# Modulation of an eight-core hybrid trunk: from one-column matmuls to VectorE products with running sums

### What does this kernel compute?

```python
def hybrid_layer(x, c, w_ada, b_ada, ...):          # x (8, 2048, 1024), c (8, 1024), w_ada (1024, 6144)
    mod = jax.nn.silu(c) @ w_ada + b_ada
    shift_m, scale_m, gate_m, shift_f, scale_f, gate_f = jnp.split(mod, 6, axis=-1)

    h = rmsnorm(x, g_mix_pre) * (1.0 + scale_m[:, None]) + shift_m[:, None]
    z = h @ w_in                                     # q, k, v, forget, pool, conv, gate columns
...
    br_a = forgetting_attention(q, k, v, fl + b_f)
    br_b = pool_mixer(pu, w_pool, pool_scale)
    br_c = short_conv(ch, cb, cc, conv_w)
    gates = jax.nn.sigmoid(gl).reshape(b, s, N_BRANCH, d)
...
    merged = gates[:, :, 0] * (br_a @ wa) + gates[:, :, 1] * (br_b @ wb) + gates[:, :, 2] * (br_c @ wc)
    y = merged @ w_out
    x = x + gate_m[:, None] * rmsnorm(y, g_mix_post)

    h2 = rmsnorm(x, g_ff_pre) * (1.0 + scale_f[:, None]) + shift_f[:, None]
    y2 = jnp.square(jax.nn.relu(h2 @ w_ff1)) @ w_ff2
    return x + gate_f[:, None] * rmsnorm(y2, g_ff_post)
```

### What does the change do?

Silu(c) is spread as a row over all 128 partitions, and w_ada comes transposed (the host lays it out, with the output column on the partition and its 1024 weights in a row). One scalar_tensor_tensor of VectorE multiplies 128 such rows by silu(c) and sums along each into one column of the modulation; 96 of them replace the 24 x 32 matmuls. The first 16 run at the start, with the eight products of tile 0 of x put between the second and the third group. The others run beside the gates, from unit 2 to unit 28 of 32: 48 in layer 0 (its remaining groups and the first four of layer 1), and 32 in layer 1. Their weights alternate between two slots of X, so tiles 0 and 1 of x for the residual are loaded after the last of them. At the start, tile 1 of x follows the landing of the v weights, tile 2 that of k, and tile 3 that of q.

```diff
@@ -112,7 +112,21 @@
 
 STEPS = [(g, h, j) for g in range(NT) for h in range(8) for j in range(4 * g + 4)]
 HEAD_END = {g * 8 + h: n for n, (g, h, j) in enumerate(STEPS) if j == 4 * g + 3}
-MODS = [(0, g) for g in range(4, 12)] + [(1, g) for g in range(12)]
+
+
+START_MODS = [(0, g) for g in (2, 3, 0, 1)]
+GATE_MODS = ([(0, g) for g in range(4, 12)] + [(1, g) for g in range(4)], [(1, g) for g in range(4, 12)])
+GATE_UNITS = (2, 29)
+
+
+def mods_beside(l, u):
+
+    n = 4 * len(GATE_MODS[l])
+    first, span = GATE_UNITS[0], GATE_UNITS[1] - GATE_UNITS[0]
+    lo, hi = (max(0, min(span, v - first)) * n // span for v in (u, u + 1))
+    return list(range(lo, hi))
+
+
 
 
 def qkv_items(t):
...
@@ -120,35 +134,25 @@
             [("q", t, c) for c in range(4)])
 
 
-def fill_items(l, part):
+def fill_items(part):
 
     if part < 2:
-        items = qkv_items(2 + part)
-        mods = ((5, 7, 10, 12), (5, 6, 7, 10, 11, 12))[part]
-        first = 4 * part
-    else:
-        items, mods, first = [], (), 10
-        for s in range(8):
-            items += [("p2", s // 4, s % 4, n) for n in range(4)]
-            items.append(("pool", s // 4, s % 4))
-        mods = (1, 5, 10, 12, 16, 20, 25, 27, 31, 36)
-    if l > 0:
-        return items
-    out = []
-    for i, item in enumerate(items):
-        out.append(item)
-        out += [("mod", first + m) for m, after in enumerate(mods) if after == i]
-    return out
-
-
-COST = {"v": 8, "k": 8, "q": 8, "p2": 8, "cum": 1, "pool": 1, "mod": 16}
...
@@ -243,10 +247,10 @@
 def build_nc():
     nc = bass.Bass("TRN2", target_bir_lowering=False, dynamic_dma_scratch_size=8192)
     xT_d = nc.dram_tensor("xT", [NT, 128, KD, TT], F32, kind="ExternalInput").ap()
-    cT_d = nc.dram_tensor("cT", [128, KD], F32, kind="ExternalInput").ap()
+    c_d = nc.dram_tensor("c", [1, D], F32, kind="ExternalInput").ap()
     vecs_d = nc.dram_tensor("vecs", [DEPTH, 128, NV], F32, kind="ExternalInput").ap()
     cons_d = nc.dram_tensor("cons", [128, NCON_D], F32, kind="ExternalInput").ap()
-    w_ada_d = nc.dram_tensor("w_ada", [DEPTH, D, 6 * D], F32, kind="ExternalInput").ap()
+    w_ada_d = nc.dram_tensor("w_ada", [DEPTH, 12, 128, 4, D], F32, kind="ExternalInput").ap()
     w_in_d = nc.dram_tensor("w_in", [DEPTH, D, IN_COLS], F32, kind="ExternalInput").ap()
     w_pool_d = nc.dram_tensor("w_pool", [DEPTH, 4, 64, 64], F32, kind="ExternalInput").ap()
     w_br_d = nc.dram_tensor("w_branch", [DEPTH, D, D], F32, kind="ExternalInput").ap()
...
@@ -349,12 +351,17 @@
                 return ysl[:, t - 2, :, :]
             return xsl[:, t % 2, :, :]
 
-        def mod_slot(l, g):
-            if l == 0 and g < 4:
-                return view(M, g * 8 * K1, 8 * K1, BF16).rearrange("p (k n) -> p k n", k=KD)
-            if MODS.index((l, g)) % 2 == 1:
-                return sqx[:]
-            return view(X, 8 * K1, 8 * K1, BF16).rearrange("p (k n) -> p k n", k=KD)
+
+        c_row = (H[:, 3, 0:4, :].rearrange("p k t -> p (k t)").bitcast(F32), view(X, 0, 4 * K1, F32))
+        sc_row = (H[:, 3, 4:6, :].rearrange("p k t -> p (k t)"), view(X, 4 * K1, 2 * K1, BF16))
+
+        def mod_slot(n):
+
+            lo = n * 8 * K1 if n < 4 else (16 + n % 2 * 8) * K1
+            return view(M if n < 4 else X, lo, 8 * K1, BF16).rearrange("p (j k) -> p j k", j=4)
+
+        MODS = START_MODS + GATE_MODS[0] + GATE_MODS[1]
+        first_of = (4, 4 + len(GATE_MODS[0]))
 
         def k8(s):
             return ring[:, s, :].rearrange("p (k n) -> p k n", k=KD)
...
@@ -457,23 +464,6 @@
                     arrived.add(n)
                     e.wait_ge(ring_in[n % RING].sem, ring_in[n % RING][n])
                 return n % RING
-
-            def modulation(l, g):
-                if l == 0 and g < 4:
-                    e.wait_ge(first_mod_in[g].sem, first_mod_in[g][0])
-                else:
-                    i = MODS.index((l, g))
-                    e.wait_ge(mod_in[i % 2].sem, mod_in[i % 2][i])
-                w = mod_slot(l, g)
-                out, full = open_bank(("mod", l, g), 7)
-                for jj in range(4):
-                    for k in range(KD):
-                        mm = e.matmul(out[:, jj:jj + 1], lhsT=w[:, k, jj * 128:(jj + 1) * 128],
-                                      rhs=sc_bf[:, k:k + 1], start=k == 0, stop=k == KD - 1)
-                        if (jj, k) == (3, KD - 1):
-                            mm.then_inc(full, 1)
-                        if k % 2 == 1:
-                            yield
 
             def x_stats(nl, what, t):
                 out, full = open_bank(("st", nl, what, t), 6 if what == "p1" else 7)
...
@@ -617,14 +605,13 @@
                     mm.then_inc(banks.full[b], 1)
 
             def attention(l):
-                quota, _ = PLAN[l]
                 fill = filling(l)
                 logits(l, 0)
                 logits(l, 1)
                 for n in range(len(STEPS)):
                     if n + 2 < len(STEPS):
                         logits(l, n + 2)
-                    for _ in range(quota[n]):
+                    for _ in range(QUOTA[n]):
                         next(fill)
                     mix_values(l, n)
                 for _ in fill:
@@ -722,10 +709,6 @@
 
             e.wait_ge(const_ready.sem, const_ready["ones"])
             x_stats(0, "p1", 0)
-            e.wait_ge(sc_ready.sem, sc_ready[0])
-            for g in (2, 3, 0, 1):
-                for _ in modulation(0, g):
-                    pass
             stretch(-1, range(U_QKV[0], U_END))
             for l in range(DEPTH):
                 attention(l)
...
@@ -813,8 +796,7 @@
                 if (nl, what, t) == (0, "p1", 0):
                     src = xsl[:, 0, k, :]
                     if k == 0:
-                        e.wait_ge(mod_ready.sem, mod_ready[0, 3])
-                        e.wait_ge(*banks.released(("mod", 0, 1)))
+                        e.wait_ge(mod_ready.sem, mod_ready[0, 0])
                 e.wait_ge(xr_ready.sem, xr_ready[nl, what, t, k])
                 e.activation(out=H[:, t, k, :], in_=src, func=AF.Identity,
                              bias=mod_sb[:, nl, sh0 + k:sh0 + k + 1],
...
@@ -930,7 +911,15 @@
                     if n in heads and heads[n] < 16:
                         take_sums(l, heads[n] // 8, heads[n] % 8)
 
+            def silu_c(n):
+
+                at = min(n, 1)
+                e.wait_ge(c_in.sem, c_in[n])
+                e.activation(out=sc_row[at], in_=c_row[at], func=AF.Silu).then_inc(sc_ready.sem, sc_ready.mark(n))
+
             def gates(l, c):
+                if c == 0:
+                    silu_c(l + 1)
                 for t in range(NT):
                     for b in range(3):
                         i = (c * NT + t) * 3 + b
@@ -994,8 +983,7 @@
                     for what, t, k in chunks_at(modu_at, u):
                         modulate(layer_of(what, l), what, t, k)
 
-            e.wait_ge(c_in.sem, c_in[0])
-            e.activation(out=sc_bf[:], in_=c_sb[:], func=AF.Silu).then_inc(sc_ready.sem, sc_ready.mark(0))
+            silu_c(0)
             for k in range(KD):
                 square_x(0, "p1", 0, k)
             reciprocal_root(0, "p1", 0)
@@ -1013,29 +1001,41 @@
 
 
         def vector_program(e):
-            def modulation(l, g):
+            def modulation(n, jj):
+
+                l, g = MODS[n]
+                j = 4 * g + jj
+                q = j // 8
                 ml, dl, vl = mod_sb[:, l, :], der[:, l, :], vec_sb[:, l, :]
-                if g == (2 if l == 0 else 0):
-                    e.wait_ge(vec_in[l].sem, vec_in[l][0])
-                key = ("mod", l, g)
-                e.wait_ge(*banks.filled(key))
-                e.tensor_tensor(out=ml[:, g * 4:(g + 1) * 4], in0=ps[7][:, 0:4],
-                                in1=vl[:, V_BADA + g * 4:V_BADA + (g + 1) * 4], op=ALU.add).then_inc(
-                    banks.release(key), 1)
-                if g in (3, 5, 9, 11):
-                    e.wait_ge(*banks.released(key))
-                if g == 3:
-                    e.scalar_tensor_tensor(out=dl[:, 0:8], in0=ml[:, 8:16], scalar=1.0, in1=vl[:, V_GMPRE:V_GMPRE + 8],
-                                           op0=ALU.add, op1=ALU.mult).then_inc(mod_ready.sem, mod_ready.mark((l, g)))
-                if g == 5:
-                    e.tensor_tensor(out=dl[:, 8:16], in0=ml[:, 16:24], in1=vl[:, V_GMPOST:V_GMPOST + 8],
-                                    op=ALU.mult).then_inc(mod_ready.sem, mod_ready.mark((l, g)))
-                if g == 9:
-                    e.scalar_tensor_tensor(out=dl[:, 16:24], in0=ml[:, 32:40], scalar=1.0, in1=vl[:, V_GFPRE:V_GFPRE + 8],
-                                           op0=ALU.add, op1=ALU.mult).then_inc(mod_ready.sem, mod_ready.mark((l, g)))
-                if g == 11:
-                    e.tensor_tensor(out=dl[:, 24:32], in0=ml[:, 40:48], in1=vl[:, V_GFPOST:V_GFPOST + 8],
```

(170 more changed lines are left out.)

### Where does the old version spend its time?

The page is one execution under the profiler, slowest core; times in us unless marked ns, Lnnn a source line. Parts: engine busy times, 40 slices in busy tenths (PEclk is TensorE's granted clock), DMA queues, the critical chain, the costliest instruction groups (busy, mean ns, idle before and its releaser), DMA issues.

```text
span 2306.8 us, 32471 instructions; the slowest of 8 cores (2300.3 to 2306.8 us)
## 1 busy us (share of the span) xinstructions
PE 2105.7 (91%) x10800; PEld 983.1 (43%) x10800; DVE 1048.3 (45%) x1457; ACT 1039.0 (45%) x1779; POOL 280.6 (12%) x267
## 2 busy tenths in 40 slices
PE   2878899999987999999998998899998799999994
PEld 1344444444433444444444444444443344444441
DVE  3355655555445830272026676555444672035103
ACT  1556777422246631262126788832225662133211
POOL 4001221211000011001130012211100001100100
PEclk9889999999999999999999999999999999999997
DMA  9459863733222777578751131073321367758771
GB/s 162 118 82 121 110 78 52 146 37 38 37 55 37 146 74 73 73 172 120 74 74 74 19 38 19 1 146 38 37 46 46 55 146 73 74 97 195 74 72 73
DMA packets 295358, 184.91 MB, mean 80 GB/s; under 512 B 219808, under 2 KB 287520, under 8 KB 291616
## 3 DMA queue, kind: packets, MB, share of 16 engines
q0 software_dynamic: 286432, 123.91, 45.6%
q1 hardware_dynamic: 8768, 58.93, 7.3%
HBM read 281.56 MB, written 25.17 MB: 133 GB/s over the span
## 4 chain that ended last, share of the span: by engine, by line
PE 82%; DVE 5%; DMA 4%; ACT 4%; issue 4%; POOL 0%; ACTq 0%; DVEq 0%; SPq 0%; POOLq 0%
PE ps L685 19%; PE ps L674 18%; PE ps L639 14%; PE ps L614 5%; PE ps L654 5%; PE ps L599 5%; PE ps L663 5%; PE ps L546 4%; PE ps L536 2%; PE ps L512 2%; DMA ring<-w_in 2%; ACT X L870 1%; ACT H L819 1%; PE ps L491 1%; DMA ring<-w_ff 1%
## 5 line engine op out<-in xcount | busy, mean ns | idle before, releaser
L674 PE MATMUL ps<-H,ring 128*128 128x512 bf16 x2048 | 453.2, 384 | 20.4 <-ACT H L819 20.1
L685 PE MATMUL ps<-M,ring 128*128 128x512 bf16 x2048 | 451.8, 379 | 0.0
L870 ACT ACTIVATE X<-ps,bias_sb 128x512 bf16<-128x512 f32 (+3 forms) x640 | 360.0, 630 | 61.2 <-PE ps L602 34.4
L639 PE MATMUL ps<-H,ring 128*128 128x512 bf16 x1536 | 362.8, 379 | 0.0
L674 PEld LDWEIGHTS ps<-H,ring 128*128 128x128 bf16 x2048 | 201.9, 99 | 269.2 <-issue 33.2
L685 PEld LDWEIGHTS ps<-M,ring 128*128 128x128 bf16 x2048 | 200.4, 98 | 241.6
L614 PE MATMUL ps<-X,M 128*128 128x512 bf16 (+3 forms) x640 | 224.5, 351 | 53.9 <-ACT X L870 53.2
L944 ACT ACTIVATE Y<-ps 128x512 f32<-128x512 f32 x192 | 114.6, 597 | 323.8 <-PE ps L639 323.7
L826 ACT ACTIVATE Y<-ps 128x512 f32<-128x512 f32 x112 | 66.7, 596 | 410.2 <-PE ps L685 372.3
L1312 DVE TENSOR_TENSOR M<-bias_sb 128x512 bf16<-128x512 f32 x128 | 88.4, 691 | 317.3 <-ACT bias_sb L965 317.1
L639 PEld LDWEIGHTS ps<-H,ring 128*128 128x128 bf16 x1536 | 150.2, 98 | 181.0
(11 more groups left out here) (133 smaller groups left out, 2152.1 us busy)
## 6 DMA issues: line engine op xcount, KB each, us to landing
ring<-w_ff POOLq DMA_DIRECT2D x64, 1024.0 KB, 10.2
ring<-w_in POOLq DMA_DIRECT2D x64, 256.0 KB, 5.8
X<-w_ada POOLq DMA_DIRECT2D x10, 1024.0 KB, 9.4
sqx<-w_ada POOLq DMA_DIRECT2D x10, 1024.0 KB, 10.1
xmix<-M SPq DMA_DIRECT2D x4, 2048.0 KB, 11.3
xff<-X SPq DMA_DIRECT2D x4, 2048.0 KB, 6.7
X<-xmix SPq DMA_DIRECT2D x4, 2048.0 KB, 12.9
outT<-X SPq DMA_DIRECT2D x4, 2048.0 KB, 8.0
```

The source lines that it names most:

```text
L639: mm = e.matmul(out[:], lhsT=k8(s)[:, k, b * 128:(b + 1) * 128], rhs=H[:, t, k, :], start=k == 0, stop=k == KD - 1)
L674: mm = e.matmul(out[:], lhsT=k8(s)[:, k, cc * 128:(cc + 1) * 128], rhs=H[:, hf * 2 + tl, k, :], start=k == 0, stop=k == KD - 1)
L685: mm = e.matmul(out[:], lhsT=k32(s)[:, kc, :], rhs=aT(kc, tl), start=kc == 0, stop=kc == 31)
L870: e.activation(out=PT[:, n % 8, off:TT], in_=ps[n % 3][:, off:TT], func=AF.Exp, bias=bias_sb[:, g, h, j:j + 1], scale=0.125).then_inc(bank ...
```

### How fast was the old version?

| | |
|---|---|
| time, three runs | 2332.79 us median (2310.91 to 2607.7) |
| the profiled execution | 2308.3 us; span of its slowest core 2306.8 us |
| spans of the 8 cores | 2300.3 to 2306.8 us, granted TensorE clock 0.975 to 0.978 |
| busy, share of the span | PE 91%, PEld 43%, DVE 45%, ACT 45%, POOL 12% |
| the chain that ended last | PE 82%, DVE 5%, DMA 4%, ACT 4%, issue 4% |
| DMA | 184.91 MB, of it 123.91 MB on GpSimd's queue |

### Faster or slower?

The kernel now needs 1.2% less time.

The kernel after takes 2281.45 us (median of 4 runs, 2279.3 to 2297.22); the kernel before 2321.85 us (median of 4, 2309.26 to 2607.7). One of the four runs of before, the one of 2607.7 us, fell in the chip's slower state and is left out of the comparison; the other three have a median of 2310.91 us. The ratio of after to before is then 0.9879, with a 95% interval of 0.9845 to 0.9913: 1.2% faster, some 29 us.

What follows compares the result with a forecast made beforehand. TensorE, busy for 91% of the span, was taken to set the time almost everywhere. Attention 28 plus start 5 minus allowance 3 gave 30 us less, 2308 to about 2280 us, range 2264 to 2308.

Steps and rivals of the forecast that it cites:

- The largest term: First layer's attention: without its twenty modulation groups TensorE saves 28 us, in matmuls and waits for weights.
- 20 us of one-column matmuls: First layer's attention: twenty sets of 32 matmuls in TensorE's order, 0.99 us each, cost about 20 us.
- 8 us of late weights: First layer's attention: TensorE waited 8.1 us for the DMA of one slot's modulation weights.
- The comparison with the second layer's attention: Second layer's attention, without modulation, took 260 us against about 290 in the first; taken to agree with the 28 us saving.
- The start: Before the first projection: VectorE's sums, 1.25 us per 1024 columns, end near 47.5 instead of 41.3 us, costing 6 us.
- The stretch behind the start: After the first projection: x loaded earlier removes 9.4 us of TensorE's waits and perhaps 2 us of low clock.
- The start as a whole: Start through the first projections: longer sums against fewer waits for x, a net gain of about 5 us.
- The gates: Beside the gates: VectorE's 5.7 us a unit fits TensorE's 7.6; 3 us allowed for seam waits, table load, late weights.
- The way to the other side: Modulation weights queue behind the ring's loads, holding VectorE until eight banks fill: 60 us, giving 2340; over 2% slower, chance 0.05.

### Why was the prediction right?

**The total.** 2280 us was forecast, 30 us below a profiled execution of 2308 us, and 2281.45 measured, some 29 us below the 2310.91 of before. The largest term was right in place and nearly in size, for reasons that were mostly other than those given. That the total fits as closely as it does is in part luck.

**What made the kernel faster.** The main cause is that the first layer's attention lost its twenty modulation groups: the stretch fell from 300.8 to 267.5 us, by 33.3, and the rest of the kernel moved by some 3 us net, the other way (the median span of the cores fell by 30.0). The forecast was 28. It was read as 20 us of one-column matmuls (twenty sets of 0.99 us) and 8 us of late weights. That split is the step that failed:

- The matmuls were nearly free. With 28 of every 32 left out, in the kernel before, the stretch took 301.5 us, and the kernel the same time (ratio 1.000). With the loads gone too, leaving them out was worth 2 us.
- The loads cost 8 us. With eighteen of the twenty left out the stretch took 292.8 us. This term was sized rightly, from the waits that the trace named.
- Their places in the plan of filling work, which gives each piece a number of ticks and spreads the ticks evenly over the steps of attention, cost 10 us. With the kernel after given the old plan, twenty empty places of 16 ticks, the stretch rose from 267.5 to 277.8 us, all of it in the part with the pool and convolution columns (168.7 to 178.9; before 178.2). A projection of 8 ticks holds eight matmuls of 512 columns. A modulation group of 16 ticks holds 32 of one column, two a tick. In its steps TensorE has little beside the two attention matmuls and goes at ScalarE's pace, 0.58 us a step in an empty place, and the other steps carry more than their share. This explains why leaving out the matmuls there gave nothing: the place stayed. It is not the whole account of that part: with few matmuls and places of 4 ticks it still took 174.9 us.
- The groups' turns through one bank are the largest part of the rest that the trace names. With most matmuls and all but two loads left out of the kernel before, the part with the projections still took 112.7 us, against 98.8 after. The trace shows 11.1 us of TensorE's waits for VectorE's small evictions from the bank that the forget gates' sums share, and 7.0 us more waiting in all than in the kernel after. An eviction of 0.15 us stood behind a reciprocal of 3.35 us, and TensorE waited 3.79 us for it.

So 33 us are about 10 for the plan's places, 8 for loads, 2 for matmuls, and 14 left, of which the waits at the bank are about 7 net. No run has the turns at the bank alone taken away, so their size rests on the waits; the other 7 us stay open.

The comparison with the second layer's attention, which has no modulation, was the better argument. The forecast read 290 against 260 us for it, 30 us; the trace has 300.8 against 269.5, 31 us, and this needs no split.

**The start.** VectorE's sums were forecast to push the first projection back by 6 us; it was 7.9 (53.4 to 61.3). The mechanism holds: with each of the sixteen sums over half of its numbers the first projection came at 57.5 us and the kernel took 2275.9 us. The sum was priced at 1.25 us and took 1.146 from start to start. What was missed is that tile 0 of x came late: its halves were squared at 19.9 and 28.9 us instead of 10.7 and 14.5, so the products of x ended, and the last eight sums began, at 39.6 us. The last weights were not what they waited for. Two things in the trace can have delayed x, and no run separates them. The vector c, now 512 KB, stands ahead of it on the queue and lands at 7.8 us, where it landed at 2.8, 5 us later; the second half of x is 14 us later. And beside the w_ada loads in their new form, whose packets are larger, x's queue moved 0.70 MB between 8 and 15 us, where it had moved 1.34.

**The stretch behind the start.** Loading x behind each weight was forecast to save 9.4 us of waits and 2 of low clock. On the slowest core of before TensorE's waits for squares of x come to 6.1 us; it takes the 3.3 us of its wait for the next tile's H to make 9.4, and those stay in the kernel after. On core 5 the waits for squares fell from 4.5 to 0.2 us, and the granted clock of the stretch rose from 0.92 to 1.00, which took 5.3 us off the busy time of the same matmuls. The stretch did shrink, by 8.3 us, but at this start it did not need the earlier loads. With x loaded after the q weights again, as before, it took 57.7 us instead of 56.3, and the kernel 2281.7 us: the projections of tile 0 start 8 us later and are still running when x lands. With the earlier loads, on the other hand, the stretch stayed short (55.7 us) when the start came back to 57.5 us. So the later start is enough by itself; whether the earlier loads would be enough at the old start of 53.4 us, as the forecast had it, was not tried. The start as a whole gained 0.4 us, not 5: the sums cost 2 us more than forecast and the stretch gained 3 less.

**The gates.** The count of VectorE's time was right: it fits. The 48 sums took 57 us out of VectorE's idle time, which fell from 96.8 to 38.9 us ahead of the gate products, and the stretch went from 222.2 to 223.2 us where 3 us were allowed.

**The way to the other side** that was named, weights queuing behind the ring and full banks, did not come: VectorE waited 5.0 us in all, once, for a load of modulation weights in the gates of layer 0, and TensorE 2.2 us for anything there.

**The sum** of these four stretches is +7.9 - 8.3 - 33.3 + 1.0 = -32.7 us, against -28 - 5 + 3 = -30; the rest of the kernel took back 2.7 us, the output projection of the second layer above all. An error of 5 us in one term and one of 5 in another cancelled, and that is the luck in the total.

### What carries over to other kernels?

When work is laid into another engine's idle steps, cost its place in the plan, not its busy time: a place with little in it leaves that step at another engine's pace (0.58 us here) and pushes work into the other steps. Look whether a sister stretch without the work exists in the same trace; its length is a better price than any sum of durations. A tiny result that goes through an in-order engine can cost what stands ahead of it there, not what it takes: here an eviction of 0.15 us held TensorE for 3.79 us.

### What did the runs show of the hardware?

VectorE's four tensor_scalar of H take 11.56 us in all in the timeline of after, core 5. The two that run beside GpSimd's two memsets take 6.93 and 3.81 us, as long as the memsets beside them (6.92 and 3.67 us); the two after them take 0.53 us each.

```profile
L1342 DVE TENSOR_SCALAR H<-X,der,mod_sb x4: 530/2170/6927, 49.3 to 60.3; 128x512 bf16<-128x512 f32 x4
```

```profile
49.02 6.92 POOL L1473 MEMSET M<- 64x8192 bf16 x1 [32.45 <-DVE M L1017]
55.99 3.67 POOL L1475 MEMSET M<- 64x4096 bf16 x1
```

Both kernels pay this (11.50 us before), so it changes nothing in the comparison. Four at 0.53 us would take 2.1 us, so by an estimate it holds the first projection back by some 9 us. The Trainium skill, page "SBUF — State Buffer", section "Who interferes with whom", says that a VectorE operation in a two-port mode and GpSimd contend for one shared port pair, which the one that issues first holds for its whole instruction; it names tensor_scalar as one that can run in such a mode. The durations agree with that, 6.93 us beside a memset of 6.92; no run without the memsets was made.

A sum with a running accumulator over 1024 bf16 columns takes 1.146 us from start to start, with a read of the accumulator of 0.08 us inside it, and over 512 columns 0.61 us.
